# Expert outputs added into the result in memory by the scatters, instead of stored, read back and combined at the end

## The chip, the core and the metric

One Trainium2 chip, of which the kernel uses one core. All data is f32. The metric is the device time in microseconds of one execution; "median" is the median of the runs shown. The engines are PE (TensorE, matmuls and transposes), DVE (VectorE), ACT (ScalarE), POOL (GpSimd) and SP (SyncE, which here only issues DMAs). ACT and POOL issue DMAs too.

## The reference, cut to what matters

Two blocks run one after the other on 512 tokens of width 2048. The first holds an attention branch and a state-space branch. The second holds a gating branch, an attention, and a mixture of experts. The change touches only the last step, in which each token goes through 2 of 32 experts:

```python
n, d = h.shape                                   # 512, 2048
g_idx = jnp.argmax(g_logits, axis=-1)            # one of 4 groups
top_val, top_idx = lax.top_k(e_logits, 2)        # 2 of its 8 experts
weights = jax.nn.softmax(top_val, axis=-1) * p_group
expert_id = g_idx[:, None] * 8 + top_idx
...
act = jax.nn.silu(xb @ w_gate[e]) * (xb @ w_up[e])     # 2048 -> 256
ys = act @ w_down[e]                                   # 256 -> 2048
picked = ys[slot].reshape(n, 2, d)
m = jnp.einsum('nkd,nk->nd', picked, weights)
...
return x + gate2 * m
```

## The kernel before, in words

**Two stages, then the experts.** The five engines run five written-out programs that meet at semaphores. `stage(0)` and `stage(1)` are the dense projections and everything around them. SP streams weight tiles of 1 MB into four slots of `RW`, PE multiplies, and DVE and ACT take the banks. The last dense projection leaves the residual (`x` of the reference's last line) in `H`, four tiles of 128 tokens in `RH`. ACT writes the normalised rows to `xn2_d` in memory (`store_row`, L1320).

**Routing, on DVE.** From the router's logits DVE finds the group and both experts of every token, with `E1` and `E2` as one-hots over 32 experts. ACT takes two exponentials for it, `group_exp` (L1611), for which DVE waits at L2264, and `pair_exp`. PE counts with triangular and all-ones matmuls how many tokens of an expert stand ahead of each one (bank `rank`, L1139 to L1143). From these ranks DVE works out a plan (L2294 to L2349): blocks of 64 slots per expert, a second block (a "twin") for up to two experts with more than 64 tokens, overflow blocks, and the order of the experts. `KEPT` = 3 experts keep the first three places of that order. For each of the 1024 (token, expert) pairs, `slot` is the place in a block and `blk` the block's column. DVE writes one-hots of both (`OS`, 128x1024, and `BV`, 8 x 52 columns). Eight matmuls over them (L1147) put into each slot the number of its token, and DVE turns these into two integer tables (L2351 to L2357): `gi`, the row to gather, and `si`, the row to scatter to. Each row is half a token's row, 1024 numbers or 4 KB. Empty slots get an index out of bounds, and such rows are not moved. Behind the tables DVE works out the order of the experts (`permi`, L2361 to L2367), which SP reads from the fourth expert on, the overflow plan, and the weights `wa` and `wb` of a token's two experts.

**The expert stage.** 34 blocks (`NST`): 32 experts and two twins. A block needs 6 pieces of weights of 1 MB: two halves of gate and up, two of down. SP streams them in a ring of 14 pieces (`expert_piece`, L594; the loop at L648): piece n is loaded once the block that used piece n-14 has passed the point named in the loop. Twins use their expert's pieces again. Per block and in this order:

- POOL gathers 128 half rows into `xg[u]` (L738), two blocks ahead.
- PE transposes them (`turn`, L1157), DVE scales and shifts them (`take_turned`, L2397 and L2401).
- PE does gate and up (`gate_up`, L1163), ACT copies and DVE multiplies (`hidden`, L2404).
- PE turns the next block's rows and then does the down projection (`down`, L1174).
- DVE multiplies the result with `gate2` into `yb[u]` (`take_y`, L2410). There are two such buffers, so DVE waits before it writes for the landing of the scatter of two blocks ago.
- POOL scatters `yb[u]` to `ys_d` (L743), which has one row for each of a token's two experts, so no row is written twice. A scatter waits for DVE alone.

**The end.** When all scatters have landed (`scattered`, L1639), SP reads `ys_d` back, 8 loads of 1 MB (L687). DVE does for each tile `H += picked0 * wa` and `H += picked1 * wb` (L2442, L2444), and ACT stores the tile to `out` (L1642). The last wait is for these four stores.

Lines L1651 to L1660 and L1231 are the helpers through which DVE and ACT record most operations. PE's records count twice: an f32 matmul instruction is two matmul records in the trace.

Of the kernel before, what the change touches and what calls it, by code (L numbers as in the profile page):

```python
# [11 lines left out]
P = 128  # L12
S = 512
# [23 lines left out]
def host_constants():  # L37
# [5 lines left out]
    def rope(rot, theta=500000.0):  # L43
# [21 lines left out]
        "half_off": p // BLK - 2.0,  # L65
        "nowhere": 4.0 * S * 8 + 2.0 * p,
# [37 lines left out]
def program(nc, a, out):  # L104

    ctx = ExitStack()
    with ctx:
# [109 lines left out]
        picked = [[r[:, 4096 * k + 2048 * (t % 2):4096 * k + 2048 * (t % 2) + 2048] for k in range(2)] for r in (RX, RW) for t in range(2)]  # L217
# [7 lines left out]
        BV = RA[:, 9728:9728 + 8 * NCOL].rearrange("p (m b) -> p m b", m=8)  # L225
# [58 lines left out]
        wa = sb("wa", [P, TT])  # L284
        wb = sb("wb", [P, TT])
# [16 lines left out]
        dot = RG[:, 4864:4888].rearrange("p (v m) -> p v m", v=3)  # L302
        perm_of = RG[0:1, 5120:6144].rearrange("p (b e) -> p b e", e=NE)
        permf = RG[0:1, 4928:4960]
        permi = sb("permi", [1, NE], I32)
# [3 lines left out]
        si = spent[1][:, 0:NCOL].bitcast(I32)  # L309
# [4 lines left out]
        ODX = [sb(f"ODX{u}", [P, 1], I32) for u in range(2)]  # L314

# [4 lines left out]
        back_d = nc.dram_tensor("back_d", (P, NOVER + 2), I32, kind="Internal").ap()  # L320
        ys_d = nc.dram_tensor("ys_d", (2 * S, D), F32, kind="Internal").ap()
# [163 lines left out]
        for n, stage in enumerate(STAGES):  # L485
# [16 lines left out]
            if n == 1:  # L502
                plan("LT", 7)
                for tt in range(TT):
                    for q in range(2):
                        plan(("hS", tt, q), 4 + (2 * tt + q) % 3)
                for x in range(2):
                    plan(("LTT", x), 4 + x)
                plan("rank", 6)
                plan("slots", 4)  # L510
# [47 lines left out]
        def _(sp):  # L558
# [86 lines left out]
            sp.wait_ge(sem("xn_stored"), 16 * TT)  # L645
            expert_piece(12)
            expert_piece(13)
            for n in range(PIECES, 6 * NE):  # L648
# [12 lines left out]
                if n >= 6 * KEPT and n % 6 == 0:  # L661
                    expert_at[0] = sp.value_load(permi[0:1, n // 6:n // 6 + 1], min_val=0, max_val=NE - 1)
# [20 lines left out]

            sp.wait_ge(sem("scattered"), 1)
            for tt in range(TT):
                for k in range(2):
                    sp.dma_start(picked[tt][k], ys_d[k * S + tt * P:k * S + (tt + 1) * P, :]).then_inc(sem(f"rows_landed{tt}"), 16)  # L687

        @block.gpsimd
        def _(pool):  # L690
# [43 lines left out]
            ys_rows = ys_d.rearrange("t (h d) -> (t h) d", h=2)  # L734
# [6 lines left out]
            def scatter(w, index):  # L741

                pool.indirect_dma_start(out=ys_rows, out_offset=bass.IndirectOffsetOnAxis(ap=index, axis=0), in_=yb[w], in_offset=None,  # L743
                                        bounds_check=4 * S - 1, oob_is_err=False).then_inc(sem(f"y_stored{w}"), 16)

            pool.wait_ge(sem("xg_zero"), 2)
            pool.wait_ge(sem("xn_stored"), 16 * TT)
# [3 lines left out]
            pool.dma_start(go_d, gi[:, NST:NCOL]).then_inc(sem("over_stored"), 16)  # L751
            pool.dma_start(back_d, si[:, NST:NCOL]).then_inc(sem("over_stored"), 16)
            for b in range(NST):
                pool.wait_ge(sem("t_done"), b + 1)
# [6 lines left out]
            with pool.Fori(0, NOVER // 2) as i:  # L761
                with pool.If(i * 2 < over):
                    for u in range(2):
                        pool.dma_start(IDX[u][:, :], go_d[:, bass.ds(i * 2 + (u + 2), 1)], allow_slow_non_contiguous=True).then_inc(sem(f"id_landed{u}"), 16)
                        pool.dma_start(ODX[u][:, :], back_d[:, bass.ds(i * 2 + u, 1)], allow_slow_non_contiguous=True).then_inc(sem(f"od_landed{u}"), 16)
# [4 lines left out]
                        pool.wait_ge(sem("y_taken"), i * 2 + (NST + 1 + u))  # L770
                        pool.wait_ge(sem(f"od_landed{u}"), i * 16 + 16)
# [4 lines left out]
        def _(pe):  # L776
# [367 lines left out]
            bk = claim("slots")  # L1144
            pe.wait_ge(sem("onehots_ready"), 1)
            for m in range(8):
                ins = nc.tensor.matmul(bk[:, 0:NCOL], OS[:, m, :], BV[:, m, :], start=m == 0, stop=m == 7)  # L1147
            full(ins, "slots")
            pe.wait_ge(sem("tables_ready"), 1)
# [32 lines left out]
            for b in range(NST):  # L1182
# [44 lines left out]
        def _(act):  # L1227
# [91 lines left out]
            def store_row(tt):  # L1319
                act.dma_start(xn2_d[tt * P:(tt + 1) * P, :], XNs[tt]).then_inc(sem("xn_stored"), 16)  # L1320
# [13 lines left out]
            def last_rows():  # L1334
# [40 lines left out]
            def load_steps(i):  # L1375

                if i >= 3:
                    filled(act, ("Y", i - 3))
                act.dma_start(Mt[i % 3].rearrange("p r l -> p (r l)"),
                              rows_d[4 * i:4 * i + 4, :].rearrange("h l -> (h l)").partition_broadcast(P)).then_inc(sem(f"rows_landed{i % 3}"), 16)  # L1380
# [9 lines left out]
            def ssd_first():  # L1390
# [6 lines left out]
                act.dma_start(rows_d, packrow[0:64, :]).then_inc(sem("rows_stored"), 16)  # L1397
                key = ("T", first["small"], 0)
                fn(kiT, filled(act, key)[:, :], ACT.Copy, *freed(key))
                act.wait_ge(sem("rows_stored"), 16)  # L1400
# [73 lines left out]
            def store_gates():  # L1474
                act.wait_ge(sem("mod_out"), 6)
                for n, v in enumerate((2, 5)):
                    act.dma_start(gates_d[n].rearrange("(p k) -> p k", k=KD), MV[:, v, :]).then_inc(sem("gate_stored"), 16)
# [9 lines left out]
            def stage(n):  # L1487
                for c in STAGES[n]:
# [18 lines left out]
                    if c == SB_AT + 1:  # L1507
# [4 lines left out]
                        act.wait_ge(sem("gate_stored"), 32)  # L1512
# [123 lines left out]
            for u in range(2):  # L1636
                act.wait_ge(sem(f"y_stored{u}"), pairs * 16 + 8 * NST)
# [8 lines left out]
        def _(dve):  # L1646
# [327 lines left out]
            def clamp(i):  # L1974

                c, g = divmod(i, SG)
                dve.wait_ge(sem(f"rows_landed{i % 3}"), 16 * (i // 3 + 1))
# [306 lines left out]
            for E, o in ((E1, o1), (E2, o2)):  # L2284
# [4 lines left out]
            ts(later, C["block_no"][:, 0:NE], KEPT - 0.5, None, ALU.is_gt)  # L2289
            bk = filled(dve, "rank")  # L2290
            ranks = bk[:, 0:P].rearrange("p (t e) -> p t e", t=TT)
            st.settle()
            tt_(prod, E12, ranks.unsqueeze(1).to_broadcast([P, 2, TT, NE]), ALU.mult)
            tt_(cnt, per(bk[:, P:P + NE], [P, NE, 7]), C["thresholds"][:, 1:8].unsqueeze(1).to_broadcast([P, NE, 7]), ALU.is_gt, *freed("rank"))  # L2294
            dve.wait_ge(*freed("rank"))
            st.settle()
            st.do(v.tensor_reduce(rank_[:, :].rearrange("p (k t) -> p k t", k=2), prod, AX.X, ALU.add))
            st.do(v.tensor_reduce(nbk[:, :], cnt, AX.X, ALU.add))
            st.settle()
# [30 lines left out]
            tt_(OS.rearrange("p m (h s) -> p m h s", h=2), slot[:, :].unsqueeze(2).unsqueeze(2).to_broadcast([P, 8, 2, BLK]),  # L2330
                C["block_no"].unsqueeze(1).unsqueeze(1).to_broadcast([P, 8, 2, BLK]), ALU.is_equal)
# [5 lines left out]
            stt(blk[:, :], full64[:, :], 1.0, dot[:, 2], ALU.is_equal, ALU.mult)  # L2337
            tt_(dot[:, 1], dot[:, 1], full64[:, :], ALU.add)
            st.settle()
            tt_(blk[:, :], blk[:, :], dot[:, 1], ALU.add)  # L2340
            st.settle()
            stt(blk[:, :], full64[:, :], 1.0, blk[:, :], ALU.min, ALU.mult)
            st.settle()
            tt_(blk[:, :], blk[:, :], dot[:, 0], ALU.add)
            st.settle()
# [123 lines left out]
```

## Time and profile before

| what | value |
|---|---|
| median of 3 runs | 2168.41 us (2166.88 to 2169.17) |
| the profiled execution, its own time | 2169.68 us |
| its span, first to last instruction | 2167.9 us |
| PE busy | 1983.9 us (92%) |
| DVE busy | 832.7 us (38%) |
| mean granted clock of PE | 0.971 |
| DMA moved | 456.44 MB, mean 211 GB/s |
| chain that ended last | PE 78%, SP's queue 15%, DMA 3%, DVE 2% |

The span is cut in 40 slices of 54 us; each digit of a slice is the busy share of an engine in tenths. PEclk 1.00 is the full clock of 2.4 GHz, and 0.50 is 1.2 GHz. The DMA share is the mean busy share of the core's 16 DMA engines. A line of the chain of waits names what was running or waited for on the path that ended last. In a timeline, the brackets at the end of a line hold the engine's idle time before it and who ended it.

### The profile page before, as it was taken

Reading aid. Unit: us, or ns where it says so; the run is one execution under the profiler, and the core shown is the slowest. Engines: PE = TensorE matmul, PEld = TensorE weight load, DVE = VectorE, ACT = ScalarE, POOL = GpSimd, SP = SyncE. Lnnn points to the kernel's source line nnn. Section 1 sums busy time; section 2 is a strip of 40 time slices with the busy share of each in tenths; the row PEclk is TensorE's granted clock in tenths of the full one; section 3 lists DMA queues with packets and bytes.
Section 4 is the critical chain, followed back from the end, with each engine's and each line's share of the span. In section 5 each row is a group of like instructions: output and inputs, shape, how many; then the busy total and the mean of one; then the engine's idle time right before and its main releaser. Section 6 shows DMA issues by size and latency. Waiting matters only on the chain.

```text
span 2167.9 us, 19420 instructions
## 1 busy us (share of the span) xinstructions
PE 1983.9 (92%) x7638; PEld 1017.5 (47%) x7638; DVE 832.7 (38%) x1379; ACT 313.7 (14%) x604; POOL 153.5 (7%) x190
## 2 busy tenths in 40 slices
PE   7999999999999999999999999999949987788771
PEld 3444545544444555444444445554435554445441
DVE  0374637341387345445341002522353322222224
ACT  0011211130310232000150112321210000000000
POOL 0000022000000000001000000000001111111110
PEclk9999999999999999999999999999969999988996
DMA  6475745244125434867123221142259999999986
GB/s 245 180 271 213 236 140 179 100 141 152 57 67 211 151 134 150 335 216 278 39 78 97 68 69 59 58 164 103 113 206 415 367 419 420 421 420 418 415 366 249
DMA packets 117558, 456.44 MB, mean 211 GB/s; under 512 B 21046, under 2 KB 21404, under 8 KB 77148
## 3 DMA queue, kind: packets, MB, share of 16 engines
q1 hardware_dynamic: 87612, 312.19, 37.7%
q0 software_dynamic: 24288, 118.31, 14.8%
q10 hardware_dynamic: 5568, 24.69, 3.0%
q8 instruction: 63, 1.03, 0.2%
q14 instruction: 27, 0.22, 0.0%
HBM read 448.78 MB, written 26.28 MB: 219 GB/s over the span
## 4 chain that ended last, share of the span: by engine, by line
PE 78%; SPq 15%; DMA 3%; DVE 2%; issue 1%; ACT 1%; ACTq 0%; DVEq 0%; POOLq 0%
PE bank L971 40%; PE bank L974 15%; SPq L598 14%; PE bank L1002 6%; PE bank L1163 4%; PE bank L793 3%; PE bank L1174 2%; DMA RW<-in_w_up 1%; DMA RW<-ys_d 1%; PE bank L839 1%; PE bank L866 1%; PE bank L1084 1%; PE bank L826 1%; DMA RH<-in_x 1%; PE bank L808 1%
## 5 line engine op out<-in xcount | busy, mean ns | idle before, releaser
L971 PE MATMUL bank<-RW,RX 128*128 128x512 f32 (+1 forms) x1536 | 630.9, 567 | 5.5 <-ACT RA L1231 3.0
L971 PEld LDWEIGHTS bank<-RW,RX 128*128 128x128 f32 x1536 | 278.5, 190 | 328.7 <-issue 327.2
L974 PE MATMUL bank<-RX,RW 128*128 128x512 f32 x768 | 337.7, 593 | 1.6 <-ACT RA L1231 1.3
L1660 DVE SCALAR_TENSOR_TENSOR RG<-RG,ccol 128x2048 f32<-128x2048 f32 x90 | 212.4, 2360 | 126.0 <-DMA RG<-in_w_mod 120.4
L971 PE MATMUL bank<-RW,RM 128*128 128x512 f32 x576 | 249.9, 593 | 1.6 <-PE bank L971 1.3
L974 PEld LDWEIGHTS bank<-RX,RW 128*128 128x128 f32 x768 | 143.6, 191 | 168.4 <-issue 166.8
L971 PEld LDWEIGHTS bank<-RW,RM 128*128 128x128 f32 x576 | 108.4, 190 | 138.0 <-issue 137.3
L2404 DVE TENSOR_TENSOR RA<-RA,bank 128x128 f32<-128x128 f32 x34 | 9.8, 287 | 332.8 <-ACT RA L1619 332.8
L1231 ACT ACTIVATE RA<-bank 128x512 f32<-128x512 f32 (+3 forms) x167 | 83.1, 537 | 297.6 <-PE bank L793 82.5
L721 POOL DMA_DIRECT2D RG<-in_w_mod x96 | 51.4, 536 | 884.2 <-DVE RG L1660 535.2
L1163 PE MATMUL bank<-RW,RG 128*64 128x256 f32 x640 | 77.5, 398 | 21.6 <-DMA RW<-in_w_up 21.6
L1163 PE MATMUL bank<-RX,RG 128*64 128x256 f32 x608 | 78.1, 417 | 19.1 <-DMA RX<-in_w_up 16.3
L1163 PE MATMUL bank<-RM,RG 128*64 128x256 f32 x608 | 75.5, 406 | 20.2 <-DMA RM<-in_w_up 20.0
L1616 ACT ACTIVATE RA<-bank 128x256 f32<-128x256 f32 x34 | 13.0, 383 | 499.5 <-PE bank L1163 499.5
L1002 PE MATMUL bank<-RW,RM 128*128 128x512 f32 x192 | 83.6, 594 | 0.7 <-PE bank L971 0.7
L1163 PEld LDWEIGHTS bank<-RW,RG 128*64 128x64 f32 x640 | 52.2, 144 | 49.5 <-issue 34.4
L1163 PEld LDWEIGHTS bank<-RX,RG 128*64 128x64 f32 x608 | 52.6, 151 | 47.1 <-issue 27.9
L1163 PEld LDWEIGHTS bank<-RM,RG 128*64 128x64 f32 x608 | 51.0, 147 | 48.1 <-issue 32.4
L743 POOL DMA_INDIRECT ys_d<-RA,dtA x34 | 34.1, 1003 | 443.1 <-DVE RA L2410 443.1
L1002 PEld LDWEIGHTS bank<-RW,RM 128*128 128x128 f32 x192 | 36.1, 190 | 46.9 <-issue 46.9
L2410 DVE TENSOR_TENSOR RA<-bank,RA 128x512 f32<-128x512 f32 x68 | 43.8, 686 | 35.9 <-PE bank L1174 35.9
L1002 PE MATMUL bank<-RW,RX 128*128 128x512 f32 x128 | 57.4, 610 | 0.0
(259 smaller groups left out, 1637.9 us busy)
## 6 DMA issues: line engine op xcount, KB each, us to landing
RG<-in_w_mod POOLq DMA_DIRECT2D x96, 1024.0 KB, 5.2
RW<-in_w_in SPq DMA_DIRECT2D x72, 1024.0 KB, 5.1
RW<-in_w_out SPq DMA_DIRECT2D x24, 1024.0 KB, 5.4
RX<-in_w_gate SPq DMA_DIRECT2D x19, 1024.0 KB
RX<-in_w_up SPq DMA_DIRECT2D x19, 1024.0 KB
RW<-in_w_gate SPq DMA_DIRECT2D x19, 1024.0 KB
RW<-in_w_up SPq DMA_DIRECT2D x19, 1024.0 KB
RM<-in_w_down SPq DMA_DIRECT2D x18, 1024.0 KB
```

The lines of the kernel that those rows point to most:

```text
L598: sp.dma_start(pieces[n % PIECES], halves[which][e]).then_inc(sem(f"piece{n % PIECES}"), 16)
L721: pool.dma_start(mring[:, s % 2, :], wm[:, kt, v * D:(v + 1) * D]).then_inc(mod_landed[s % 2], 16)
L743: pool.indirect_dma_start(out=ys_rows, out_offset=bass.IndirectOffsetOnAxis(ap=index, axis=0), in_=yb[w], in_offset=None, bounds_check=4 * ...
L793: ins = nc.tensor.transpose(bk[0:src.shape[1], n * P:n * P + src.shape[0]], src, ident[0:src.shape[0], 0:src.shape[0]])
L971: ins = nc.tensor.matmul(banks[j][:, 0:width], act[:, ka, j * P:(j + 1) * P], W[:, s, kt % 4, 0:width], start=kt == 0, stop=kt == kk - 1)
L974: ins = nc.tensor.matmul(banks[j][:, :], W[:, s, kt % 4, j * P:(j + 1) * P], act[:, kt, :], start=kt == 0, stop=kt == kk - 1)
L1002: ins = nc.tensor.matmul(bk[:, :], act[:, ka, j * P:(j + 1) * P], W[:, s, kt % 4, :], start=kt == 0, stop=kt == kk - 1)
L1163: ins = nc.tensor.matmul(ps[2][lo:lo + 64, 0:256], xgT[u][:, j, h, :], w[:, j, :], start=h + j == 0, stop=h + j == 8)
L1174: ins = nc.tensor.matmul(ps[4 + n][64 * half:64 * half + 64, :], hb[u][:, m, :], wd[:, 1024 * half + n * 512:1024 * half + (n + 1) * 512], ...
L1231: st.do(nc.scalar.activation(dst, src, func, **kw), s, v)
L1660: st.do(v.scalar_tensor_tensor(out=dst, in0=x, scalar=sc, in1=y, op0=op0, op1=op1), s, n)
L2410: ins = v.tensor_tensor(yb[u][:, part], ps[4 + n][:, :], gate2[:, part], ALU.mult)
```

## The change

1. The scatters add: their destination is `out` itself (one row per half token), with `compute_op=ALU.add`. `ys_d`, its 8 loads, the combination on DVE and the four last stores are gone. `take_y` multiplies with `gate2` and with a per-slot weight. Each scatter waits for the landing of the one before it, and the first one for the residual.
2. The residual `H` is stored to `out` by ACT ahead of the expert stage, between the zeroing of `xg` and ACT's first exponential for the routing.
3. The per-slot weights come out of the matmuls that make the tables: these have 104 columns instead of 52 (`BVW`), half with token numbers and half with `wa` or `wb`.
4. The tables are made in two parts. The first 3 columns, blocks 0 to 2, come from the ranks alone: 8 matmuls of 3 columns (`slots0`), before the plan. POOL starts its gathers after these (`first_tables`). The plan follows, DVE takes the first turned block, and only then come the other tables. PE does their matmuls (`slots`) behind `gate_up` of block 0.
5. `permi` is computed on 32 partitions with 32 columns instead of on one with 1024; the overflow plan moves behind block 2. Several semaphores of ACT's stores share one name (`act_stored`), with the counts adjusted.

```diff
@@ POOL
-                pool.indirect_dma_start(out=ys_rows, out_offset=..., in_=yb[w], in_offset=None,
-                                        bounds_check=4 * S - 1, oob_is_err=False).then_inc(sem(f"y_stored{w}"), 16)
+                pool.indirect_dma_start(out=out_rows, out_offset=..., in_=yb[w], in_offset=None,
+                                        bounds_check=2 * S - 1, oob_is_err=False, compute_op=ALU.add).then_inc(sem(f"y_added{w}"), 16)
...
-            pool.wait_ge(sem("tables_ready"), 1)
+            pool.wait_ge(sem("first_tables"), 1)
             gather(0, gi[:, 0:1])
             gather(1, gi[:, 1:2])
...
             for b in range(NST):
+                if b == 1:
+                    pool.wait_ge(sem("tables_ready"), 1)
...
                 pool.wait_ge(sem("t_done"), b + 1)
                 gather(b % 2, gi[:, column(b + 2):column(b + 2) + 1])
                 pool.wait_ge(sem("y_taken"), b + 1)
-                scatter(b % 2, si[:, column(b):column(b) + 1])
+                if b == 0:
+                    pool.wait_ge(sem("out_stored"), 16 * TT)
+                if b:
+                    pool.wait_ge(sem(f"y_added{1 - b % 2}"), 16 * ((b + 1) // 2))
+                scatter(b % 2, gi[:, column(b):column(b) + 1])
@@ SP
-            sp.wait_ge(sem("scattered"), 1)
-            for tt in range(TT):
-                for k in range(2):
-                    sp.dma_start(picked[tt][k], ys_d[...]).then_inc(sem(f"rows_landed{tt}"), 16)
@@ ACT
                 for u in range(2):
                     fn(xg[u], ..., ACT.Copy, sem("xg_zero"), scale=0.0)
+                for tt in range(TT):
+                    act.dma_start(out[0, tt * P:(tt + 1) * P, :], H[:, tt, :]).then_inc(sem("out_stored"), 16)
...
-            for tt in range(TT):
-                act.wait_ge(sem("out_ready"), tt + 1)
-                act.dma_start(out[0, tt * P:(tt + 1) * P, :], H[:, tt, :]).then_inc(sem("out_stored"), 16)
@@ PE
-            bk = claim("slots")
-            pe.wait_ge(sem("onehots_ready"), 1)
+            bk = claim("slots0")
+            pe.wait_ge(sem("first_onehots"), 1)
             for m in range(8):
-                ins = nc.tensor.matmul(bk[:, 0:NCOL], OS[:, m, :], BV[:, m, :], ...)
+                ins = nc.tensor.matmul(bk[:, 0:KEPT], OS[:, m, :], BV0[:, m, :], ...)
...
                     gate_up(u, h, ...)
+                if b == 0:
+                    slots()
@@ DVE
+            tt_(BV0, E8[:, :, 0:KEPT], per(C["pick_no"], [P, 8, KEPT]), ALU.mult)
...
+            st.do(v.tensor_reduce(rank_[:, :].rearrange("p (k t) -> p k t", k=2), prod, AX.X, ALU.add))
+            tt_(spots, rank_[...], spot_no, ALU.is_equal, sem("first_onehots"))
...
+            index_columns(filled(dve, "slots0")[:, 0:KEPT], "slots0", 0, KEPT)
+            dve.sem_inc(sem("first_tables"), 1)
...
-                    ins = v.tensor_tensor(yb[u][:, part], ps[4 + n][:, :], gate2[:, part], ALU.mult)
+                    ins = v.scalar_tensor_tensor(out=yb[u][:, part], in0=ps[4 + n][:, :], scalar=weight, in1=gate2[:, part], op0=ALU.mult, op1=ALU.mult)
...
-            for tt in range(TT):
-                dve.wait_ge(sem(f"rows_landed{tt}"), 16 * (6, 5, 5, 0)[tt] + 32)
-                row = H[:, tt, :]
-                stt(row, picked[tt][0], wa[:, tt:tt + 1], row, ALU.mult, ALU.add)
-                st.settle()
-                stt(row, picked[tt][1], wb[:, tt:tt + 1], row, ALU.mult, ALU.add, s=sem("out_ready"))
```

On PE, between the rank matmuls and the second block, before:

```order
L1141 MATMUL bank<-RA,cst 128x32
L1147 MATMUL bank<-RA 128x52 x8
L1157 MATMUL bank<-cst,RA 128x128 x8
L1163 MATMUL bank<-RX,RG 64x256 x32
L1168 MATMUL bank<-cst,RA 128x128 x2
```

and now:

```order
L1144 MATMUL bank<-RA,cst 128x32
L1150 MATMUL bank<-RA 128x3 x8
L1167 MATMUL bank<-cst,RA 128x128 x8
L1173 MATMUL bank<-RX,RG 64x256 x32
L1158 MATMUL bank<-RG,RA 128x104 x8
L1178 MATMUL bank<-cst,RA 128x128 x2
```

The 8 table matmuls have shrunk to 3 columns (L1150), and 8 of 104 columns (L1158) stand behind the 32 of `gate_up` of block 0 (L1173).

On ACT, between the last rows of the router's input and the exponentials, now:

```order
L1332 DMA xn_d<-RM 128x2048
L1243 ACTIVATE RA<-cst 128x1024 x2
L1368 DMA out<-RH 128x2048 x4
L1243 ACT_TABLE_LOAD
L1243 ACTIVATE RA<-RA 128x16
```

The four stores of the residual (L1368) are new here; the table load and the exponential that DVE waits for stand behind them.

On DVE, from the ranks to the first block, now (`tot` holds ranks, `dt_` the table of rows):

```order
L1662 TENSOR_TENSOR RA<-RA,bank 128x256
L2308 TENSOR_REDUCE tot<-RA 128x8
L1662 TENSOR_TENSOR RA<-tot,cst 128x1024
L1662 TENSOR_TENSOR RA<-bank,cst 128x224
L2316 TENSOR_REDUCE nacum<-RA 128x32
L1668 TENSOR_SCALAR RA<-bank,cst 128x3
L1668 TENSOR_SCALAR RA<-bank 128x3
L1671 SCALAR_TENSOR_TENSOR RA<-bank,RA 128x3
L1671 SCALAR_TENSOR_TENSOR dt_<-RA,cst 128x3
L1662 TENSOR_TENSOR RA<-tot,cst 128x56
```

The one-hots of 1024 columns and the four operations on the table stood behind the plan; now the plan (from the last row shown) starts behind them, and it writes the one-hots a second time further down.

## Rows read from the trace of the kernel before

**Rows 1.** The page: the span, and DMA busy tenths in 40 slices.
```profile
span 2167.9 us, 19420 instructions
...
DMA  6475745244125434867123221142259999999986
```

**Rows 2.** Chain of waits, expert stage: start us, us, who, operation and line, instructions.
```profile
1608.91 9.70 PE bank L1163 x64
...
1624.64 6.93 PE bank L1163 x64
...
1636.95 6.93 PE bank L1163 x64
...
1754.57 4.34 SPq L598
...
2122.17 3.61 PE bank L1174 x16
```

**Rows 3.** Timeline of the end: start us, us, engine, line, operation, operands.
```profile
2127.88 1.00 POOL L743 DMA_INDIRECT ys_d<-RA,dtA  x1 [12.94 <-DVE RA L2410]
2130.55 2.00 SPq L687 DMA_DIRECT2D RX<-ys_d  x4
...
2142.67 21.33 ACTq L1642 DMA_DIRECT2D out<-RH  x4
...
2161.28 2.35 DVE L1660 SCALAR_TENSOR_TENSOR RH<-RW,wb,RH 128x2048 f32<-128x2048 f32 x1
```

**Rows 4.** Windows: us, busy of PE, PEld, DVE, ACT, POOL; PEclk, DMA share, GB/s.
```profile
1588.00:1591.00 3.00, 0.00 (x0) 0.00 (x0) 2.83 (x10) 0.00 (x0) 0.00 (x0) 0.50 0.51 216
1613.00:1617.00 4.00, 4.00 (x36) 2.45 (x34) 0.00 (x0) 0.00 (x0) 0.00 (x0) 0.86 0.20 33
1680.00:1685.00 5.00, 4.52 (x30) 2.27 (x28) 2.66 (x4) 0.66 (x2) 0.00 (x0) 1.00 0.76 304
1685.00:1690.00 5.00, 5.00 (x44) 3.01 (x42) 1.43 (x3) 0.00 (x0) 1.43 (x2) 1.00 0.04 16
1850.00:1950.00 100.00, 79.91 (x523) 47.60 (x520) 24.52 (x36) 3.96 (x12) 11.56 (x12) 0.91 1.02 420
```

**Rows 5.** Timeline between router logits and first block, on DVE, PE and POOL.
```profile
1584.26 0.42 DVE L1651 TENSOR_TENSOR RA<-RA,bank 128x256 f32<-128x256 f32 x1 [2.41 <-PE bank L1141]
...
1585.08 0.42 DVE L2297 TENSOR_REDUCE tot<-RA 128x8 f32<-128x256 f32 x1
...
1589.19 1.22 DVE L1651 TENSOR_TENSOR RA<-tot,cst 128x1024 f32<-128x1024 f32 x1
...
1591.43 0.95 DVE L2335 TENSOR_REDUCE RG<-RG 128x24 f32<-128x768 f32 x1
...
1594.66 3.63 PE L1147 MATMUL bank<-RA 128*128 128x52 f32 x16 [10.45 <-DVE RA L1651]
...
1599.00 0.27 DVE L1660 SCALAR_TENSOR_TENSOR dt_<-RA,cst 128x52 int32<-128x52 f32 x1
...
1600.41 1.35 POOL L738 DMA_INDIRECT RA<-xn_d,dt_  x1 [141.83 <-DVEq L2359]
...
1604.20 1.94 PE L1157 MATMUL bank<-cst,RA 128*128 128x128 f32 x8 [5.91 <-DMA RA<-xn_d,dt_]
```

**Rows 6.** ScalarE: timeline before the routing's exponential, and issue times of line L1642.
```profile
1575.18 1.28 ACT L1231 ACT_TABLE_LOAD   x1
...
L1642 ACTq DMA_DIRECT2D out<-RH x4: 338/342/362, 2142.7 to 2163.7; - x4
```

**Rows 7.** Issue to landing: scatters of line L743, then gathers of line L738.
```profile
DMA to landing us min/median/max: 2.6/8.3/9.2
...
DMA to landing us min/median/max: 3.3/10.2/11.7
```

**Rows 8.** POOL's queue from 1600 to 1690 us, then from 1690 to 2132 us.
```profile
q0 software_dynamic: 1953, 3.43, 11.0%
...
q0 software_dynamic: 8191, 13.39, 8.2%
```

More of the change, by code:

```diff
@@ L314, in program @@
         ODX = [sb(f"ODX{u}", [P, 1], I32) for u in range(2)]
+        WDX = [sb(f"WDX{u}", [P, 1]) for u in range(2)]
         rows_d = nc.dram_tensor("rows_d", (TT * 16, P), F32, kind="Internal").ap()
@@ L1143, in _, with slots @@
             full(ins, "rank")
-            bk = claim("slots")
-            pe.wait_ge(sem("onehots_ready"), 1)
+            bk = claim("slots0")
+            pe.wait_ge(sem("first_onehots"), 1)
             for m in range(8):
-                ins = nc.tensor.matmul(bk[:, 0:NCOL], OS[:, m, :], BV[:, m, :], start=m == 0, stop=m == 7)
-            full(ins, "slots")
-            pe.wait_ge(sem("tables_ready"), 1)
+                ins = nc.tensor.matmul(bk[:, 0:KEPT], OS[:, m, :], BV0[:, m, :], start=m == 0, stop=m == 7)
+            full(ins, "slots0")
+            pe.wait_ge(sem("first_tables"), 1)
+            def slots():
+                bk = claim("slots")
+                pe.wait_ge(sem("onehots_ready"), 1)
+                for m in range(8):
+                    ins = nc.tensor.matmul(bk[:, 0:2 * NCOL], OS[:, m, :], BVW[:, m].rearrange("p v b -> p (v b)"), start=m == 0, stop=m == 7)
+                full(ins, "slots")
             def turn(w, landed, taken):
@@ L2414, in _ @@
             take_turned(0, 1)
+            stt(blk[:, :], full64[:, :], 1.0, dot[:, 2], ALU.is_equal, ALU.mult)
+            tt_(dot[:, 1], dot[:, 1], full64[:, :], ALU.add)
+            st.settle()
+            tt_(blk[:, :], blk[:, :], dot[:, 1], ALU.add)
+            st.settle()
+            stt(blk[:, :], full64[:, :], 1.0, blk[:, :], ALU.min, ALU.mult)
+            st.settle()
+            tt_(blk[:, :], blk[:, :], dot[:, 0], ALU.add)
+            st.settle()
+            eq, dest = BVW[:, :, 1], BVW[:, :, 0]
@@ new lines, in _ @@
+            tt_(eq, per(blk[:, :], [P, 8, NCOL]), C["block_no"][:, 0:NCOL].unsqueeze(1).to_broadcast([P, 8, NCOL]), ALU.is_equal)
+            dve.wait_ge(sem("pair_exp"), 1)
+            wa, wb = wab[:, 0:TT], wab[:, TT:2 * TT]
+            ts(wa, e2v[:, :], 1.0, None, ALU.add)
+            st.settle()
+            st.do(v.reciprocal(wa, wa))
+            st.settle()
+            tt_(wa, wa, pg[:, :], ALU.mult)
+            tt_(dest, eq, per(C["pick_no"], [P, 8, NCOL]), ALU.mult)
+            st.settle()
@@ new lines, in _ @@
+            tt_(wb, wa, e2v[:, :], ALU.mult)
+            st.settle()
+            tt_(eq, eq, per(wab[:, :], [P, 8, NCOL]), ALU.mult, sem("onehots_ready"))
+            stt(perm_of, per_e[:, 0], C["row_no"], C["block_no"][:, 0:NE], ALU.is_equal, ALU.mult)
+            st.settle()
+            st.do(v.tensor_reduce(permf, perm_of, AX.X, ALU.add))
+            st.settle()
+            st.do(v.tensor_copy(permi[:, :], permf))
+            st.settle()
+            dve.sem_inc(sem("order_known"), 1)
@@ new lines, in overflow @@
+            def overflow():
+                tt_(over_of, bend[0:1, :].unsqueeze(1).to_broadcast([1, NOVER, NE]), per(C["block_no"][0:1, 0:NOVER], [1, NOVER, NE]), ALU.is_le)
+                st.settle()
+                st.do(v.tensor_reduce(blke[:, :], over_of, AX.X, ALU.add))
+                st.settle()
+                ts(blke[:, :], blke[:, :], NE - 1.0, None, ALU.min)
+                st.settle()
+                st.do(v.tensor_copy(blki[:, :], blke[:, :]))
+                st.do(v.tensor_copy(nbi[:, :], bend[0:1, NE - 1:NE]))
+                st.settle()
+                dve.sem_inc(sem("over_known"), 1)
```

143 lines of the change are left out of this document (57 added, 86 removed).

## The prediction

> **What bounds the kernel now.** I read the page first. DMA is 90% busy or more in slices 31 to 38 of 40 [rows 1], which is the expert stage but for its start and its last block. The chain of waits says how that stage runs. From 1608.91 us the chain is on PE, with `gate_up` every 12.3 us (1624.64, 1636.95). From 1754.57 us it is in SP's queue, on the issue of weight pieces, and it ends with `down` at 2122.17 [rows 2]. So the 14-piece lead lasts until about 1754. From there on the weight stream decides, at a DMA share of 1.02 and 420 GB/s [rows 4]. An engine that gets 1 us faster there gains nothing, and 0.42 MB more on the DMA engines costs 1 us. The stage has one hole: the share falls to 0.76 and then 0.04 between 1680 and 1690 [rows 4], when twins use up time but free no pieces. That is 0.24 * 5 + 0.96 * 5 = 6.0 us. PE's progress ends the hole, so two things follow. What comes before it reaches the end only through PE. What DMA moves after it adds its full time.
>
> The timeline of the end shows what stands behind the last block: the last scatter issued at 2127.88, the read-back from 2130.55, and then loads, DVE and stores in turn until the span ends at 2167.9 [rows 1, 3]. The timeline of the routing shows a chain of short DVE operations with one leg on PE, to the first gather at 1600.41 and PE's first transposes at 1604.20 [rows 5]. The DMA share falls to 0.51 in 1588 to 1591 [rows 4], so I take the preload of pieces to end at 1589.5.
>
> The sum is made against the profiled execution, 2169.68 us, which is 1.3 us above the median of 2168.41.
>
> **The end: -36.9 us.** All from 2130.55 to 2167.9 goes, the 8 loads, the 8 DVE operations of 2.35 us and the 4 stores: 37.35 us [rows 1, 3]. What is left is the wait for the last scatter. The plain one landed 2.6 us after its issue [rows 7], which is why SP starts at 2130.55. The added read of the old rows lengthens this. No row shows by how much; between nothing and another 1.6 us (2.6 less the 1.0 of issue), I take 0.5, since only the read's round trip is new and the engines are otherwise empty.
>
> **The start: -3.7 us.** Work it along the path.
> - ACT's four stores of the residual stand ahead of the table load at 1575.18 [rows 6], and DVE waits for the exponential behind it. Four issues at 342 ns and their gaps are 1.5 us, all on the path. If SP's pieces fill the queues, an issue may take 0.7 us (362 is the longest of these four, so this is my allowance), and the price is up to 3.
> - Ranks at 1584.26: product 0.42, reduction 0.42 and the one-hots, 1.22 for 1024 columns [rows 5]. These end at 1586.4. The table matmuls took 3.63 us for 16 records at 52 columns [rows 5], at a granted clock of 0.50 as around them [rows 4]. I leave it at that for 3 columns (at least half is loading weights; below: 2 us less), so 1590.0. Four small DVE operations (the last one was 0.27 at 52 columns) make it 1590.9, and POOL's start 1.0 later, 1591.9. With ACT's 1.5: the first gather at 1593.4 instead of 1600.41.
> - DVE still has the plan to do before it takes the turned block. Before, this was 1585.83 (behind the reductions) to 1592.38 (the end of the last reduction) [rows 5], 6.6 us; with the second one-hots it is the same, 1592.4 to 1599.0. So DVE would be ready when PE has turned the block, and does not decide unless the gather lands at once.
> - The gather now meets traffic. The residual is 4.19 MB, 10.0 us at 420 GB/s [rows 4]. The preload ends at 1589.5, so DMA is busy until 1599.5. A gather took 3.8 us from issue to PE's start with DMA idle (1600.41 to 1604.20 [rows 5]), and 10.2 in the median of all, most of them under load [rows 7]. 1593.4 + 3.8 = 1597.2 is the lower bound and 1603.6 the upper one. I take 1600.5, a little behind the end of the load. That is 3.7 us earlier than 1604.20, with -7 and -0.6 as ends.
>
> The Trainium skill (DMA: Bandwidth & Descriptors, Anatomy of one DMA — SWDGE (gpsimd) path) gives such a DMA about 2.0 us and its bytes at 436 GB/s. By that, 0.5 MB would land after 3.2 us, at 1596.6, and the total would be some 4 us lower; the row of 10.2 us speaks against it under load.
>
> **Matmuls behind block 0: +2.3 us.** 16 records of 104 columns. The clock is 0.86 on average in 1613 to 1617 [rows 4], having been at 1.2 GHz before; block 0 goes on to 1618.6 (1608.91 and 9.70 [rows 2]). So this batch falls at full clock: half of 3.63, 1.8 us. DVE works up the tables (5 operations, about 1.2) while it should wait for ACT's silu, which delays `hidden` by about 0.5. Both are before the hole, where PE decides, so they count in full. Ends: 1 and 4.5. The second half of the routing on DVE, `permi` and the overflow plan lie beside PE's 9.7 us of `gate_up`; without that cover they would cost what they take, some 5 us.
>
> **The adds: +16.0 us.** A token's pair is still two half rows of 4 KB, so 2048 rows (8.4 MB) go out as before. New is that the old row is read. POOL's queue carried 3.43 MB before 1690 and 13.39 MB after it, gathers and scatters together [rows 8]; half is scatters. The 1.7 MB before 1690 take 4.1 us and fit in the hole of 6.0. The 6.7 MB after it, at 420 GB/s, are 16.0 us on a stream with no slack. Below, the price is 0, if the read is hidden beside the write side. Above, one exposed round trip of 1.6 us per scatter, 28 * 1.6 = 45 us more. I take the plain read: the nearest rows are the gathers, which read the same rows' bytes at this rate.
>
> The Trainium skill (Collectives: The Full Stack, The bandwidth ceiling: the fold count and why AG ≠ RS ≠ AR) says that an add in the DMA path costs because it has two source reads on one ring. By that the free add is unlikely and the sum is the one here; no row of this trace has such a DMA.
>
> **What costs nothing.** `take_y` with a scalar keeps its kind of operation and size; DVE is free there. Waiting for the scatter before: blocks are 12.3 us apart at the tightest, a scatter lands after 8.3, at most 9.2 us [rows 7], and 128 old rows are 8 per engine, 0.5 MB or 1.2 us. 10.4 is below 12.3. Queued behind that wait on POOL is the gather of three blocks on, which has more than a block of slack. The residual's stores have landed by 1600, long before the first scatter.
>
> **Sum:** 2169.68 - 36.9 - 3.7 + 2.3 + 16.0 = 2147.4 us, and on the median's scale 2146.1. Own range: the ends of the start and of the matmuls make it 2141.5 to 2151.4, and 3 us more on either side for the last landing and the rows' traffic make it 2138 to 2155. A measurement of this kernel can tell about 0.2% (4.3 us) from no change.
>
> **Rivals.**
> 1. *The add is free to the stream.* Reads of old rows run in gaps of the write side. For it: rows are few against 8 KB packets of weights. Against it: a share of 1.02 leaves no gap. 2146.1 - 16.0 = 2130.
> 2. *The add stalls the DMA engines, and the kernel is slower.* Place: the 28 scatters after 1690. Each must have its old rows before it writes, and the weights behind it on the same engines wait a round trip, 1.6 us: +45, 2191 us. It decides from 26.6 / 28 = 0.95 us per scatter (2172.7); between 0.64 and 0.95 us there is no difference to be seen. For it: nothing in the trace shows an add's price. Against it: gathers also wait for memory, at no visible loss of rate.
> 3. *Scatters in series become the bound.* Margin 12.3 - 10.4 = 1.9 us. If a landing took 17 us, 34 * 17 = 578 us would stand where 521.6 (1608.91 to 2130.55) are: +56 instead of +16, 2186 us. It also shows as PE waiting for gathers or for `y_taken`.
> 4. *The early tables bring nothing.* The gather waits out the load, or ACT's issues block: 2150 to 2153, still within the forecast's own range.
>
> **Chances.** The forecast with rival 4: 0.62. Rival 1: 0.15. An add that costs about as much as the end gives: 0.06. Rival 2: 0.13, rival 3: 0.04. So faster 0.77, same 0.06, slower 0.17. The range reaches from rival 1 with a small allowance, 2127, over the forecast to the end of "same", 2172, and leaves out about 0.19.
>
> **What would show it.** The span ends within 3 to 5 us of the last scatter's issue. PE's first `gate_up` near 1605, and one batch of table matmuls of about 1.8 us behind it. From the hole on, POOL's queue carries about 6.7 MB more, or shows the same bytes and the weights move more slowly, and the time from the hole's end (1690) to the last `down` grows by 16 us. It would be wrong by rival 1 if that time stays at 432 us, and by rival 2 if it grows by over 35. The end is wrong if something else than the last scatter is waited for.

## The result, and the profile after

| | before | changed |
|---|---|---|
| median of 7 runs | 2168.41 us (2165.68 to 2171.53) | 2161.98 us (2158.90 to 2167.25) |
| ratio, 95% interval | | 0.9969 (0.9959 to 0.9979) |
| profiled execution, its span | 2169.68, 2167.9 us | 2158.96, 2157.2 us |

The kernel is faster by 0.3%, some 6.4 us where 22.3 were forecast, and 2162.0 lies inside the stated range (2127 to 2172). The profiled execution is among the fastest of the changed kernel, 3 us below its median; the profile of before is 1.3 us above its own.

The chain of waits of the changed kernel (start us, us, who, line) has the rows that answer to [rows 2]. The row at 1558.22 is the last tile of the dense stage. First the same tile in the chain of before:

```profile
1559.88 7.08 PE bank L1002 x16
```

```profile
1558.22 7.08 PE bank L1005 x16
...
1603.07 8.45 PE bank L1173 x64
...
1618.70 6.93 PE bank L1173 x64
...
1630.99 6.93 PE bank L1173 x64
...
2139.15 3.61 PE bank L1184 x16
```

These rows cut the time behind the dense stage in three. *Start* runs from that last tile to the second `gate_up`, *stage* from there to the last `down`, and *end* from there to the span's end. Each number below is a difference of two such rows. The last column is the sum.

| run | start | stage | end | sum |
|---|---|---|---|---|
| before | 64.8 | 497.5 | 45.7 | 608.0 |
| changed | 60.5 | 520.4 | 18.1 | 599.0 |
| change | -4.3 | +22.9 | -27.7 | -9.0 |
| forecast | -1.4 | +16.0 | -36.9 | -22.3 |

The other 1.7 us of the profiled difference of 10.7 lie ahead of the row at 1558.22, in code that the change does not touch. The start is lucky in this execution: three runs of the next section have the same code up to there (E1, E2, E6) and show -1.7 to -3.4.

**The end.** The timeline has the last scatter (start us, us, engine, line), and the view by line shows POOL's loop over overflow blocks (L762) and the program's last instructions on the queues (L108): count, shortest, median and longest in ns, first and last start in us.

```profile
2145.00 1.59 POOL L738 DMA_INDIRECT out<-RA,dt_  x1 [12.48 <-DVE RA L2390]
```

```profile
L762 POOLq COMPARE_BRANCH  x8: 40/45/53, 2146.4 to 2150.7; - x8
...
L108 DVEq DRAIN  x1: 17/17/17, 2148.1 to 2148.1; - x1
L108 ACTq COMPARE_BRANCH  x1: 38/38/38, 2149.8 to 2149.8; - x1
L108 PEldq DRAIN  x1: 8/8/8, 2149.9 to 2149.9; - x1
...
L108 POOLq DRAIN  x1: 6238/6238/6238, 2150.8 to 2150.8; - x1
L108 SPq EVENT_SEMAPHORE  x1: 17/17/17, 2157.2 to 2157.2; - x1
```

The scatter starts at 2145.0. ACT, which waits for it to land, passes at 2149.8. That is 4.8 us later, where the plain one had taken 2.6 [rows 7] and the forecast had 3.1. But the span ends at 2157.2, and POOL's DRAIN of 6238 ns alone fills the time from 2150.8 to 2157.0. Ahead of it POOL runs eight empty turns of the overflow loop, which end at 2150.7: there is no overflow block here. The view of before has the same instruction:

```profile
L107 POOLq DRAIN  x1: 6520/6520/6520, 2132.2 to 2132.2; - x1
```

There it ran from 2132.2 to 2138.7, beside loads, DVE and stores that lasted until 2167.9.

**The stage.** Windows as in [rows 4] (us, busy of PE, PEld, DVE, ACT, POOL, then PEclk, DMA share, GB/s), and POOL's DMA queue behind the hole as in [rows 8]:

```profile
1680.00:1685.00 5.00, 5.00 (x50) 3.32 (x48) 1.41 (x2) 0.00 (x0) 2.24 (x2) 1.00 0.47 101
1685.00:1690.00 5.00, 4.52 (x36) 2.76 (x34) 1.34 (x3) 0.66 (x2) 0.39 (x1) 1.00 0.87 254
1850.00:1950.00 100.00, 77.66 (x519) 46.52 (x520) 21.05 (x30) 3.75 (x12) 15.79 (x12) 0.91 1.02 400
```

```profile
q0 software_dynamic: 7952, 12.90, 11.3%
```

The share is the same 1.02, the rate 400 GB/s for 420. The old rows that the add reads are not in the bytes (12.90 MB for 13.39 in a window of nearly the same length) but they are in the queue's time, 11.3% of the engines for 8.2%. The hole has shrunk to (0.53 + 0.13) * 5 = 3.3 us of 6.0: adds ahead of it have filled the rest, as forecast (E2, with plain scatters, has the long hole again).

**The start.** First DVE's wait for the exponential in the timeline of before, then the changed kernel's timeline, answering to [rows 5, 6]:

```profile
1576.79 0.17 DVE L2265 TENSOR_REDUCE pg<-RA 128x4 f32<-128x16 f32 x1 [0.40 <-ACT RA L1231]
```

```profile
1571.87 1.02 ACTq L1368 DMA_DIRECT2D out<-RH  x2
...
1573.69 1.28 ACT L1243 ACT_TABLE_LOAD   x1 [0.19 <-issue]
...
1575.30 0.17 DVE L2276 TENSOR_REDUCE pg<-RA 128x4 f32<-128x16 f32 x1 [0.57 <-ACT RA L1243]
...
1585.05 3.55 PE L1150 MATMUL bank<-RA 128*128 128x3 f32 x16 [2.32 <-DVE RA L1662]
...
1590.37 1.09 POOL L733 DMA_INDIRECT RA<-xn_d,dt_  x1 [133.37 <-DVEq L2330]
...
1598.38 1.95 PE L1167 MATMUL bank<-cst,RA 128*128 128x128 f32 x8 [9.79 <-DMA RA<-xn_d,dt_]
```

The stores' issues (L1368) lie beside ACT's own work, and DVE waited 0.57 us for the exponential, for 0.40 before. The table matmuls took 3.55 us at 3 columns, for 3.63 at 52. The first gather starts at 1590.37 and PE's first transposes 8.0 us behind it. Later, behind `gate_up` of block 0, is the batch of 104 columns:

```profile
1611.44 2.03 PE L1158 MATMUL bank<-RG,RA 128*128 128x104 f32 x16
```

### The profile page after: what moved, and what is told of

Read it like the earlier page. It is cut to its first block, busy times and chain, and to the rows that moved or that the text cites. A ratio compares the mean times of both kernels' runs of the same rounds, so it can differ in the third digit from the quotient of the medians.

```text
span 2157.2 us, 19478 instructions
## 1 busy us (share of the span) xinstructions
PE 1986.6 (92%) x7654; PEld 1019.2 (47%) x7654; DVE 817.4 (38%) x1377; ACT 313.7 (15%) x604; POOL 174.1 (8%) x190
## 3 DMA queue, kind: packets, MB, share of 16 engines
q1 hardware_dynamic: 86460, 303.80, 36.9%
## 4 chain that ended last, share of the span: by engine, by line
PE 77%; SPq 17%; DMA 2%; issue 1%; ACT 1%; DVE 1%; ACTq 0%; POOL 0%; POOLq 0%; DVEq 0%
PE bank L974 40%; SPq L598 16%; PE bank L977 15%; PE bank L1005 6%; PE bank L1173 4%; PE bank L796 3%; PE bank L1184 2%; DMA RW<-in_w_up 1%; PE bank L842 1%; PE bank L869 1%; PE bank L1087 1%; PE bank L829 1%; DMA RH<-in_x 1%; PE bank L811 1%; PE bank L1167 0%
## 5 line engine op out<-in xcount | busy, mean ns | idle before, releaser
L1173 PE MATMUL bank<-RW,RG 128*64 128x256 f32 x640 | 79.5, 406 | 22.2 <-DMA RW<-in_w_up 22.1
L1173 PE MATMUL bank<-RM,RG 128*64 128x256 f32 x608 | 75.6, 406 | 23.8 <-DMA RM<-in_w_up 23.7
L1173 PE MATMUL bank<-RX,RG 128*64 128x256 f32 x608 | 75.1, 405 | 24.2 <-DMA RX<-in_w_up 21.3
L738 POOL DMA_INDIRECT out<-RA,dt_ x34 | 54.2, 1593 | 444.7 <-DVE RA L2390 444.7
L1173 PEld LDWEIGHTS bank<-RW,RG 128*64 128x64 f32 x640 | 54.4, 146 | 49.9 <-issue 31.1
L1173 PEld LDWEIGHTS bank<-RM,RG 128*64 128x64 f32 x608 | 51.4, 147 | 51.4 <-issue 35.9
L1173 PEld LDWEIGHTS bank<-RX,RG 128*64 128x64 f32 x608 | 51.2, 146 | 51.0 <-issue 32.5
L2390 DVE SCALAR_TENSOR_TENSOR RA<-bank,dtA,RA 128x512 f32<-128x512 f32 x68 | 47.9, 746 | 42.5 <-PE bank L1184 42.5
```

Source lines behind the costliest of these rows:

```text
L738: pool.indirect_dma_start(out=out_rows, out_offset=bass.IndirectOffsetOnAxis(ap=index, axis=0), in_=yb[w], in_offset=None, bounds_check=2 ...
L1173: ins = nc.tensor.matmul(ps[2][lo:lo + 64, 0:256], xgT[u][:, j, h, :], w[:, j, :], start=h + j == 0, stop=h + j == 8)
L2390: ins = v.scalar_tensor_tensor(out=yb[u][:, part], in0=ps[4 + n][:, :], scalar=weight, in1=gate2[:, part], op0=ALU.mult, op1=ALU.mult)
```

## The experiments

Each experiment changes the changed kernel at one place (E5 at two), but for E7, which takes scatters, residual and end back to the kernel before. Start, stage and end are the three parts defined above, in us, read from the profile of each. Ratios are to the kernel before, on the same chip. Its median was 2168.85 us on the chip of E1 to E4 and 2167.63 on that of E5 to E7, so medians of different chips compare to about 1 us; the column "to before" is the median less the one of the kernel before beside it, and -6.4 in the changed kernel.

| run | median us | to before | ratio (95%) | start | stage | end |
|---|---|---|---|---|---|---|
| E1 loop skipped | 2157.42 | -11.4 | 0.9942 (0.9928 to 0.9956) | 62.8 | 520.7 | 14.1 |
| E2 plain scatters | 2138.08 | -30.8 | 0.9856 (0.9841 to 0.9871) | 63.1 | 497.6 | 18.4 |
| E3 no residual | 2155.13 | -13.7 | 0.9937 (0.9924 to 0.9951) | 56.6 | 520.3 | 18.1 |
| E4 late tables | 2169.30 | +0.5 | 1.0004 (0.9995 to 1.0013) | 70.3 | 520.4 | 18.1 |
| E5 residual later, loop skipped | 2151.44 | -16.2 | 0.9925 (0.9912 to 0.9939) | 56.7 | 521.1 | 13.9 |
| E6 half of the adds | 2146.59 | -21.0 | 0.9905 (0.9890 to 0.9920) | 61.4 | 507.0 | 18.1 |
| E7 early tables alone | 2162.04 | -5.6 | 0.9978 (0.9969 to 0.9987) | 57.0 | 497.5 | 45.3 |

**E1: does POOL's own program end the span?**

```diff
             over = pool.value_load(nbi[0:1, 0:1], min_val=0, max_val=NOVER - 1)
-            with pool.Fori(0, NOVER // 2) as i:
-                with pool.If(i * 2 < over):
+            with pool.If(0 < over):
+                with pool.Fori(0, NOVER // 2) as i:
+                    with pool.If(i * 2 < over):
...
```

> POOL's eight empty turns of the overflow loop are skipped by one branch when there is no overflow. In the changed kernel POOL runs them from about 2145.7 to 2150.7 us and then a DRAIN of 6.24 us, and the span ends with that DRAIN at 2157.2. Theory A (POOL's own end is the tail, loop and DRAIN each at their own length): the DRAIN starts some 4.5 us earlier and keeps 6.2 us, so the span ends about 8 us after the last scatter's start instead of 12.2; the time falls by 4 to 5 us against the changed kernel (about 2157). Rival B (the DRAIN waits for the last DMA's completion, so its end is tied to the scatter and not to the loop): the DRAIN starts earlier and is longer by as much; no change.

Measured: 2157.42, that is 4.6 us below the changed kernel's median, or 5.0 with each set against the kernel before; the intervals of their ratios do not meet. The end in the profile is 4.0 us shorter. The timeline's last scatter and the view of the last lines:

```profile
2150.14 1.59 POOL L738 DMA_INDIRECT out<-RA,dt_  x1 [12.80 <-DVE RA L2391]
```

```profile
L108 POOLq DRAIN  x1: 6861/6861/6861, 2151.3 to 2151.3; - x1
```

The DRAIN starts 1.2 us behind the scatter's start, where it had been 5.8, and takes 6.86 us. Of the 0.6 more, 0.4 can be the rest of the scatter's own issue, which runs until 2151.7; that is not shown. From the scatter's start to the DRAIN's end it is 8.0 us for 12.0. Theory A holds, and B falls. What is left of the end is the DRAIN: ACT has passed 3 us before its end, at 2155.0.

**E2: is the add what the stage grew by?**

```diff
-   bounds_check=2 * S - 1, oob_is_err=False, compute_op=ALU.add)
+   bounds_check=2 * S - 1, oob_is_err=False)
```

> The scatters write without adding (the sum of residual and experts is left out); every wait, table and store is as in the changed kernel. Theory A (the add's second read is what the stage grew by): from the end of the hole in the weight stream to the last weight packet the time falls from 453.7 us to about 430, the median to about 2138, and scatter rows take 160 ns on a DMA engine instead of 328. Rival B (the growth of the stage is from the waits of the scatters on each other, or from the new order at the start): the stage stays within 5 us of 453.7.

Measured: 2138.08, on the mark. Chain of waits, window and POOL's queue of this run:

```profile
1622.18 6.93 PE bank L1173 x64
...
2119.82 3.61 PE bank L1184 x16
```

```profile
1850.00:1950.00 100.00, 77.43 (x540) 46.23 (x536) 25.26 (x36) 3.96 (x12) 12.12 (x12) 0.95 1.02 420
```

```profile
q0 software_dynamic: 7920, 12.82, 7.9%
```

With the same waits of one scatter on the other, the stage is back at 497.6 us, the rate at 420 GB/s and POOL's queue at 7.9%. So all 22.8 us belong to the add, and waits in series behind plain scatters cost nothing. With adds, too, the trace of the changed kernel puts POOL's idle time before each of the 34 scatters down to DVE and none to a landing. The longest gap between the starts of two weight packets in the hole is 6.2 us here, 6.1 before and 2.7 in the changed kernel.

The end, with the last scatter plain (timeline, then lines):

```profile
2125.67 1.00 POOL L738 DMA_INDIRECT out<-RA,dt_  x1 [13.13 <-DVE RA L2390]
```

```profile
L108 ACTq COMPARE_BRANCH  x1: 38/38/38, 2128.8 to 2128.8; - x1
...
L108 POOLq DRAIN  x1: 6524/6524/6524, 2131.4 to 2131.4; - x1
```

It landed after 3.1 us instead of 4.8, and the end is no shorter, 18.4 us for 18.1: POOL decides it.

The packet records of the DMA engines, from the end of the hole to the last weight packet, tell what they are made of:

```text
                          before    changed   plain (E2)
length, us                 430.1      453.7      430.1
weight packets             19712      19712      19712
  their time, us           387.5      389.6      387.3
rows gathered/scattered     3126       3238       3126
  their time, us            31.5       50.4       31.4
one added row, ns              -        328          -
one plain row, ns            160        160        160
no packet, us                5.4        7.9        5.7
```

Times are sums over the 16 engines divided by 16. An added row takes 328 ns where a plain one takes 160. Of the 23.7 us, 19.0 are the rows' own (about 1700 rows that took over 240 ns, the added ones, by the 168 ns more, over 16 engines, are 17.9; the other 1.1 are the 112 more rows that fall behind the earlier hole, at 160 ns), 2.1 are slower weight packets and 2.5 idle engines.

**E3: does the residual's traffic delay the first gather?**

```diff
-                for tt in range(TT):
-                    act.dma_start(out[0, tt * P:(tt + 1) * P, :], H[:, tt, :]).then_inc(sem("out_stored"), 16)
...
-                if b == 0:
-                    pool.wait_ge(sem("out_stored"), 16 * TT)
```

> The four stores of the residual and the waits for them are left out, so the result lacks the residual. Theory A (they delay the first gather by their traffic): the first gather lands some 4 us earlier (3.8 us from issue to PE's start instead of 8.0), DVE's plan then decides, PE's first gate_up starts 3 to 4 us earlier; this comes out of the time in full, as PE decides up to the hole, so about 2158. Rival B (the hole or the weight stream swallows it): the start moves, the total stays within 1 us of the changed kernel.

Measured: 2155.13, 6.9 us below the changed kernel's median, more than both theories said. The timeline of its start:

```profile
1591.01 1.09 POOL L733 DMA_INDIRECT RA<-xn_d,dt_  x1 [133.15 <-DVEq L2325]
...
1594.58 1.94 PE L1165 MATMUL bank<-cst,RA 128*128 128x128 f32 x8 [5.34 <-DMA RA<-xn_d,dt_]
...
1599.61 0.30 PEld L1171 LDWEIGHTS bank<-RX,RG 128*64 128x64 f32 x4 [3.49 <-DVE RG L2376]
```

The gather is through in 3.6 us, and the start is 56.6 us, 3.9 below the changed kernel's profile and 4.8 to 6.5 below the other runs with that start. It comes out of the total in full: stage and end are as they were. Theory A, with a start that is 3.9 to 6.5 us shorter where 3 to 4 were expected.

**E4: what are the early tables worth?** The second tables, their matmuls and their DVE operations go ahead of the first block:

```diff
-            pool.wait_ge(sem("first_tables"), 1)
+            pool.wait_ge(sem("tables_ready"), 1)
             gather(0, gi[:, 0:1])
...
                 full(ins, "slots")
+            slots()
...
-                if b == 0:
-                    slots()
```

> The second tables are made ahead of the first block (their matmuls, their DVE operations and POOL's first gather wait for them), with the adds and the residual store as changed. Theory A (the early tables are worth what the start gained): PE's first gate_up comes 10 to 12 us later (5.6 us of DVE work, 3.6 to 4 of matmuls at 1.2 GHz, the gather's 3.8 us behind them instead of under the load), less the 2 us batch behind block 0: the time rises by 8 to 10 us, to about 2171. Rival B (the start is swallowed by the hole of the weight stream): under 3 us.

Measured: 2169.30, 7.3 us above the changed kernel and no faster than the kernel before. The chain of its start and end:

```profile
1557.12 7.08 PE bank L1004 x16
...
1598.30 3.73 PE bank L1157 x16
...
1612.26 9.12 PE bank L1174 x64
...
1627.41 6.93 PE bank L1174 x64
...
2147.80 3.61 PE bank L1185 x16
```

The batch takes 3.73 us ahead of the gathers, `gate_up` starts 55.1 us behind the last dense tile instead of 44.9, and the whole difference of the start, 9.8 us, is in the profile's total (2167.67 for 2158.96, with 1.1 us the other way ahead of the row at 1557.12). Theory A; the medians' 7.3 is under the 8 to 10 expected, as the changed kernel's start varies. It also says that adds and the residual's store without the early tables gain nothing.

**E5: move the residual's stores.** The loop is skipped as in E1, and ACT issues the stores behind the first gathers:

```diff
             fn(e2v[:, :], e2v[:, :], ACT.Exp, sem("pair_exp"))
+            for u in range(2):
+                act.wait_ge(sem(f"xg_landed{u}"), 16)
+            for tt in range(TT):
+                act.dma_start(out[0, tt * P:(tt + 1) * P, :], H[:, tt, :]).then_inc(sem("out_stored"), 16)
```

> The changed kernel with POOL's overflow loop skipped, and with the four stores of the residual issued only when the first two gathers have landed. The run without those stores had PE's first gate_up 40.6 us after the start of the last dense matmuls, the changed kernel 44.9 to 46.0. Theory A (the stores cost their delay of the first gather, and there is idle DMA time for them behind the gathers, some 8 us until the weight stream resumes and 2.7 us in its hole): the start gains about 4 us and the stage keeps its 454 us behind the hole, so about 2153 against 2157.4 with the loop skipped alone. Rival B (the 10 us of stores only move into the weight stream): 2157 or more.

Measured: 2151.44, all runs within 0.8 us. Timeline and chain:

```profile
1590.11 1.09 POOL L733 DMA_INDIRECT RA<-xn_d,dt_  x1 [133.19 <-DVEq L2333]
...
1593.64 1.95 PE L1168 MATMUL bank<-cst,RA 128*128 128x128 f32 x8 [5.31 <-DMA RA<-xn_d,dt_]
...
1595.40 4.09 ACTq L1630 DMA_DIRECT2D out<-RH  x4
```

```profile
1598.71 8.96 PE bank L1174 x64
...
1614.85 6.93 PE bank L1174 x64
...
2135.98 3.61 PE bank L1185 x16
```

The gather is through in 3.5 us, the start is 56.7, and the stage is 0.4 us longer than in E1: the 4.2 MB fit where the DMA engines were idle, but for 0.4 us. By the medians it is 6.0 us below E1, which ran on another chip; with each set against the kernel before it is 4.8, near the 4.4 expected, while the intervals of the two ratios overlap. No execution of E1 is as fast as the slowest of E5, even with 1.2 us taken off for the chip. This kernel is at 0.9925 of before, 9.8 us further below it than the changed kernel.

**E6: every second scatter adds.**

```diff
-                scatter(b % 2, gi[...])
+                scatter(b % 2, gi[...], **({} if b % 2 else dict(compute_op=ALU.add)))
```

> Every second scatter (odd blocks) writes without adding, so half of the additions are left out; the waits stay. Theory A (each added row costs the DMA engines a second read, and nothing else depends on the add): behind the hole the stage takes 442 us, halfway between 454 and 430, and the median is about 2150. Rival B (an add costs through a threshold, such as a queue of adds that follow each other): far from halfway, under 435 or over 449.

Measured: 2146.59. Second `gate_up` and last `down` in the chain of waits:

```profile
1619.71 6.93 PE bank L1173 x64
...
2126.70 3.61 PE bank L1184 x16
```

The stage is 507.0 us, where halfway between 497.6 and 520.4 is 509.0, and 440.0 behind the hole in the packet records, for the 442 expected. These have some 790 added rows behind the hole, a little under half of 1700. So the price goes with the added rows. The median is 3.4 us lower than expected. With each run set against the kernel before, it is 2.4 below halfway between the changed kernel and E2 (-21.0 for -18.6), and 2.0 of that are in the stage.

**E7: the early tables alone, in the kernel before.** Plain scatters into `ys_d`, no store ahead, the old end; index columns for the scatters are made with those of the gathers (one line of the edit is shown). The tables keep their 104 columns and `permi` its new form, so "alone" takes in these two.

```diff
                 stt(gi[:, cols], fsc[:, cols], C["half_off"], fgo[:, cols], ALU.add, ALU.add)
+                ts(si[:, cols], fsc[:, cols], C["half_off"], None, ALU.add)
```

> The kernel before, with the early tables alone: plain scatters to the buffer, no store of the residual ahead, the read-back and the four stores at the end as before. Theory A (what the early tables give without the residual's traffic is what the run without those stores showed, 40.6 us to the first gate_up against 49.0 before): the second gate_up comes 8 us earlier, the hole stays 6 us long and the stage 430 us, so the time is 8 us below the kernel before, about 2160.5. Rival B (the start helps only together with the rest, as the hole swallows it): within 2 us of the kernel before.

Measured: 2162.04 (2159.82 to 2167.57), 5.6 us below the kernel before. Second `gate_up` and last `down`:

```profile
1615.28 6.93 PE bank L1175 x64
...
2112.77 3.61 PE bank L1186 x16
```

The profile, which is of the fastest execution, shows the 8 us (start 57.0 for 64.8, stage 497.5, end 45.3), and the median gives less than that. Theory A's mechanism, with its size reached in part of the executions only. This part alone gives 5.6 us, where the whole change gave 6.4, and the intervals of the two ratios overlap.

## Why the prediction was wrong

The view of what bounds the stage was right: a start that PE carries to the hole, and a weight stream behind it to which every added byte is added. The sum missed by 16 us on the median's scale, in two terms that were too good.

1. **"The end: -36.9" failed in the sentence "What is left is the wait for the last scatter".** The end gave 27.7 us. Work that had lain beside the read-back came to light: POOL's eight loop turns and its DRAIN of 6.2 us. The forecast let the span end 3.1 us behind the start of the last scatter; it ended 12.2 us behind it. E1 took away the turns alone and got 4 to 5 us. The prediction costed this work at nothing and did not name it, though the trace of before has it, in the DRAIN at 2132.2. The last add's landing was a smaller miss, 4.8 us for 3.1, and decides nothing, as POOL ends later (E2).
2. **"The adds: +16.0" was the right mechanism with too small a size.** The stage grew by 22.9. A plain read of the old rows was forecast at the nearest rows' rate, and an added row takes about twice a plain one's time, 328 ns for 160. The added rows behind the hole cost 17.9 us more than plain ones, against the 16.0 that half the queue's bytes gave. What was missing is the cost to the others, slower weight packets and idle engines, some 4.6 us, and 1.1 us of rows that moved behind the hole. By the Trainium skill (Collectives: The Full Stack, The bandwidth ceiling: the fold count and why AG ≠ RS ≠ AR) the add is costly for its two source reads on one ring; the 2.05-fold time of a row agrees.
3. **"The start: -3.7" came out near, in part by luck.** Up to `gate_up` of block 0 the way from the last dense tile is 4.2 us shorter in the changed kernel's profile and in E6, 3.3 in E1 and 3.1 in E2. Two errors went against each other. ACT's 1.5 us did not occur: a DMA issue lies beside ACT's own work, and DVE's wait grew from 0.40 to 0.57 us. The gather under the load took 8.0 to 9.1 us where I had 7.1. By the Trainium skill (DMA: Bandwidth & Descriptors, Anatomy of one DMA — SWDGE (gpsimd) path) such a gather would take an estimated 3.2 us; that fits E5 (3.5), where the DMA share was 0.00 in 1588 to 1590, and not the changed kernel.
4. **"Matmuls behind block 0: +2.3" was too high.** The batch took 2.03 us for 1.8, but the time from the end of `gate_up` of block 0 to the second `gate_up` grew from 6.0 to 7.2 us only, in every profile that has the batch there but E7's (7.35); in E4, which has it elsewhere, it is 6.0. So the batch costs 1.2 us. `gate_up` of block 0 itself varies more than that: 9.70 us before, 8.45 in the changed kernel's profile and 9.86 in E1. The clock granted to it differs. The first row is the changed kernel's, whose `gate_up` starts at 1603.07, the second is E1's, with a start at 1606.53:

```profile
1606.00:1609.00 3.00, 3.00 (x32) 1.94 (x30) 0.71 (x4) 0.00 (x0) 0.00 (x0) 1.00 0.00 0
```

```profile
1609.00:1612.00 3.00, 3.00 (x16) 1.66 (x14) 1.14 (x5) 0.00 (x0) 0.00 (x0) 0.50 0.00 0
```

   It was 1.00 from 3 us after the start in the one, and still 0.50 up to 5.5 us after it in the other.
5. **"What costs nothing" held.** Scatters in series cost nothing, a landing of at most 11.2 us being below the 12.3 between blocks. Rivals 1 and 3 are out. Rival 2, a stalled engine, is there in small: 2.5 us more of idle time over 28 scatters, 0.09 us each, not 0.95.

With the measured terms the sum closes: -27.7 + 22.9 and a start between -1.7 and -4.3 give -6.5 to -9.1, and the medians differ by 6.4. What stays open is what POOL's DRAIN spends its 6 us on, as no run removes it, and why the changed kernel and E7 spread over 8 us from run to run while E5 spreads over 0.8; one profiled execution of each shows a part of it, the clock in block 0.

## What to carry to other kernels

- Before an end stage is taken away, list what every engine does beside it, its queue's instructions that count as idle too (empty loop turns, DRAINs). The longest of these becomes the new end.
- A DMA that adds is paid in the DMA engines' time and not in the bytes shown. Moved from an idle end into a stream that is already the bound, the adds gave back 22.9 of the 27.7 us that the end had gained.
- A bulk store that nobody waits for soon is best issued behind the small DMAs on the path (E5: four stores issued at 1595.4 instead of about 1572 are worth 4.8 us against E1, each set against the kernel before).

## What was not expected of the hardware

- POOL's DRAIN at the program's end took 6.2 to 6.9 us (6.24, 6.52 and 6.86 in the profiles shown), whether its last scatter had landed before it began (changed kernel) or was still being issued (E1).
- A scatter that adds holds POOL for 1.59 us instead of 1.00, and the one with nothing else in flight lands after 4.8 us instead of 2.6 (before) or 3.1 (E2).
- Beside the adds the other queues' packets slow down a little: 8 KB weight packets took 316.3 ns on average for 314.5 (389.6 and 387.5 us by 16 engines over 19712).
